# Odd layer: first weight units split ahead of the tokens, two projections side by side, the rest of the stage reordered

### What is the reference?

```python
def odd_mixer(h_lat, h_ctx, w_in, ...):
    def lru_coeffs(xc, d):
        r = sigmoid(blockdiag(xc, gate_a_w[d], gate_a_b[d]))
        i = sigmoid(blockdiag(xc, gate_x_w[d], gate_x_b[d]))
        log_a = -LRU_C * r * softplus(-lam[d])
        return exp(log_a), sqrt(-expm1(2.0 * log_a)) * (i * xc)
    def spatial_gate(u, v):          # chunks of 128 tokens, 4 groups of 128 features
        vb = layernorm(gelu(v), sg_norm_g).reshape(b, n, 128, 4, 128)
        mixed = einsum('gij,bnjgc->bnigc', sg_w, vb) + sg_b.T[:, :, None]
        return gelu(u) * mixed.reshape(b, length, 512)
    xc_c = dwconv(h_ctx @ w_in[:, :512], conv_w, conv_b, LRU_PAD_LEFT)
    xb, gb, u, v = split(h_lat @ w_in, (512, 512, 512, 512))
    xc = dwconv(xb, conv_w, conv_b, LRU_PAD_LEFT)
    for d, reverse in enumerate((False, True)):
        h_c, h_c_last = linear_scan(*lru_coeffs(xc_c, d), zero, reverse)
        h_l, _ = linear_scan(*lru_coeffs(xc, d), h_c_last, reverse)
        h_lat_dirs.append(h_l)
    y_rec = (h_lat_dirs[0] + h_lat_dirs[1]) * gelu(gb)
    return concatenate([y_rec, spatial_gate(u, v)], axis=-1) @ w_out
```

### What was edited?

- The units `xb0` to `xb2` are split at the start of the odd layer's work on ScalarE and VectorE, ahead of the norm and the token split.
- `job_pair` runs two projections together on each token piece, in both layers.
- The order of the filling changes: one projection behind every item, then two or three value tiles; all `gb` units use one slot, and the loads and splits of the units follow.
- The layer norm's gain is applied to the values before the mix, the bias after it, into `vln`; the mix stands in the item loop behind `u2`, and the product with `u` is made by feature group, in place in `uS`. The product with `gb` is made in place in `HL`, behind each pair of items.
- The output projection reads its input from these places (`mixed_tile`), `hN` lies elsewhere in the odd layer, and four of the first expert units are loaded later.

```diff
@@ -149,7 +149,8 @@
-        hN = [R_H[:, 8192 + D * i:8192 + D * (i + 1)].rearrange("p (k t) -> p k t", k=KC) for i in range(2)]
+        hN = [[region[:, a + D * i:a + D * (i + 1)].rearrange("p (k t) -> p k t", k=KC) for i in range(2)]
+              for region, a in ((R_H, 8192), (R_M, 10240))]
@@ -164,8 +165,8 @@
-        sgb = R_M[:, 14848:15360].rearrange("p (g n) -> p g n", g=4)
-        cat1 = R_C[:, 0:8192].rearrange("p (k t) -> p k t", k=KC)
+        sgain = R_M[:, 14848:15360]
+        sgb = R_M[:, 14336:14848].rearrange("p (g n) -> p g n", g=4)
@@ -230,9 +231,9 @@
-                     ("w0", O_V, 1), ("w1", O_V + P, 2), ("gb0", O_GB, 0), ("w2", O_V + 2 * P, 1), ("w3", O_V + 3 * P, 2),
-                     ("gb1", O_GB + P, 0), ("gb2", O_GB + 2 * P, 1), ("gb3", O_GB + 3 * P, 2),
-                     ("u0", O_U, 0), ("u1", O_U + P, 1), ("u2", O_U + 2 * P, 2), ("u3", O_U + 3 * P, 0)]
+                     ("w0", O_V, 1), ("w1", O_V + P, 2), ("gb0", O_GB, 0), ("gb1", O_GB + P, 0), ("gb2", O_GB + 2 * P, 0),
+                     ("gb3", O_GB + 3 * P, 0), ("w2", O_V + 2 * P, 1), ("w3", O_V + 3 * P, 2),
+                     ("u0", O_U, 0), ("u1", O_U + P, 0), ("u2", O_U + 2 * P, 1), ("u3", O_U + 3 * P, 2)]
@@ -254,15 +255,15 @@
-        fill = [[("v", i) for i in range(6)], [("v", 6), ("v", 7), ("gb", 0)],
-                [("v", i) for i in range(8, 14)], [("v", 14), ("v", 15), ("gb", 1)],
-                [("gb", 2)], [("gb", 3), ("u", 0)], [("u", 1)], [("u", 2), ("u", 3)]]
+        fill = [[("gb", 0)] + [("v", i) for i in (0, 1, 2)], [("gb", 1)] + [("v", i) for i in (3, 4, 5)],
+                [("gb", 2)] + [("v", i) for i in (6, 7)], [("gb", 3)] + [("v", i) for i in (8, 9, 10)],
+                [("u", 0)] + [("v", i) for i in (11, 12, 13)], [("u", 1)] + [("v", i) for i in (14, 15)],
+                [("u", 2)] + [("mix", t) for t in range(TL)], [("u", 3)]]
         for it in range(8):
             odd_order += [("ga", it), ("gx", it)] + fill[it]
-        split_behind = {("xb", 0): ["xb3"], ("xb", 1): ["w0"], ("xb", 2): ["w1"], ("xb", 3): ["gb0"], ("v", 7): ["w2", "w3"],
-                        ("gb", 0): ["gb1"], ("v", 15): ["gb2", "gb3"], ("gb", 1): ["u0"], ("gb", 2): ["u1"],
-                        ("gb", 3): ["u2"], ("u", 0): ["u3"]}
-        odd_jobs = [(k, i, T if k in ("xb", "ga", "gx") else LAT, "act") for k, i in odd_order if k != "v"]
+        split_behind = {("xb", 1): ["xb3", "w0"], ("xb", 2): ["w1"], ("xb", 3): ["gb0"], ("v", 2): ["gb1"], ("v", 5): ["gb2"],
+                        ("v", 7): ["gb3"], ("ga", 3): ["w2", "w3"], ("v", 10): ["u0"], ("v", 13): ["u1"], ("ga", 6): ["u2", "u3"]}
+        odd_jobs = [(k, i, T if k in ("xb", "ga", "gx") else LAT, "act") for k, i in odd_order if k not in ("v", "mix")]
...
@@ -577,6 +576,24 @@
+        def job_pair(pe, j, u, h_from):
+            banks_free(pe, j)
+            banks_free(pe, j + 1)
+            pe.wait_ge(weight_low_done, u + 2)
+            for part, (c0, cn) in enumerate(SPLIT):
+                for k in range(KC):
+                    pe.wait_ge(h_low_done, h_from + KC * part + k + 1)
+                    for x in range(2):
+                        o = wide((j + x) % 2, T)[:, c0:c0 + cn]
+                        wh = whigh[slot_of[u + x]].rearrange("p (k n) -> p k n", k=KC)
+                        wl = wlow[slot_of[u + x]].rearrange("p (k n) -> p k n", k=KC)
+                        pe.matmul(o, wh[:, k, :], tokens_of(R_Hr, k, c0, cn), start=(k == 0), stop=False)
+                        pe.matmul(o, wl[:, k, :], tokens_of(R_Hr, k, c0, cn), start=False, stop=False)
+                        ins = pe.matmul(o, wh[:, k, :], tokens_of(R_Cr, k, c0, cn), start=False, stop=(k == KC - 1))
+                        if part == len(SPLIT) - 1 and k == KC - 1:
+                            ins.then_inc(job_done, 1)
@@ -603,8 +620,8 @@
-            for j in range(3):
-                job(pe, j, j, h_from=0 if j == 0 else None)
+            job_pair(pe, 0, 0, 0)
+            job(pe, 2, 2)
...
@@ -1192,25 +1209,34 @@
+        def mixed_tile(l, i):
+            if l == 0:
+                return [(0, KC, cat[:, :, i * P:(i + 1) * P])]
+            return [(0, 4, HL[:, :, i * P:(i + 1) * P])] + \
+                   [(k, k + 2, region[:, KC * LAT:KC * T].rearrange("p (g t) -> p g t", g=2)[:, :, i * P:(i + 1) * P])
+                    for k, region in ((4, R_H), (6, R_C))]
         def act_tile_high(act, l, i):
-            src = (cat, cat1)[l]
...
-                    act.wait_ge(spatial_gate_applied, TL)
+                    act.wait_ge(spatial_gate_applied, TL + 4)
             if i >= 2:
                 act.wait_ge(projected, NT * l + i - 1)
-            nc.scalar.copy(cathi[i % 2], src[:, :, i * P:(i + 1) * P]).then_inc(mixed_high_done, 1)
+            for k0, k1, src in mixed_tile(l, i):
+                ins = nc.scalar.copy(cathi[i % 2][:, k0:k1, :], src)
+            ins.then_inc(mixed_high_done, 1)
         def dve_tile_low(dve, l, i):
-            src = (cat, cat1)[l]
             dve.wait_ge(mixed_high_done, NT * l + i + 1)
-            nc.vector.tensor_tensor(catlo[l][:, :, i * P:(i + 1) * P], src[:, :, i * P:(i + 1) * P], cathi[i % 2],
-                                    ALU.subtract).then_inc(mixed_low_done, 1)
+            for k0, k1, src in mixed_tile(l, i):
+                ins = nc.vector.tensor_tensor(catlo[l][:, k0:k1, i * P:(i + 1) * P], src, cathi[i % 2][:, k0:k1, :], ALU.subtract)
+            ins.then_inc(mixed_low_done, 1)
...
@@ -1352,9 +1378,17 @@
-                if 1 <= i <= 6:
-
+                if l == 0 and 1 <= i <= 6:
                     load_first_unit(sp, l, i - 1)
+                if l == 1 and 1 <= i <= 2:
+                    load_first_unit(sp, l, i - 1)
+                if l == 1 and i == 7:
+                    sp.wait_ge(mixed_low_done, NT + TL)
+                    for u in (2, 3, 4):
+                        load_first_unit(sp, l, u)
+                if l == 1 and i == nt:
+                    sp.wait_ge(logits_done, NT + TL)
+                    load_first_unit(sp, l, 5)
...
@@ -1938,18 +1972,20 @@
-                else:
-                    job(pe, j, index[f"{kind}{b}"], h_from=len(MODULATED) if (kind, b) == ("xb", 0) else None)
+                elif kind == "mix":
+                    pe.wait_ge(v_normed, TL)
+                    if b >= 2:
+                        pe.wait_ge(spatial_gate_applied, b - 1)
+                    for g in range(4):
+                        ins = pe.matmul(ps[:, 6 + b % 2, g * P:(g + 1) * P], vln[:, b, g * P:(g + 1) * P], sgwT[:, g, :],
+                                        start=True, stop=True)
+                    ins.then_inc(spatial_mixed, 1)
+                elif (kind, b) == ("xb", 0):
+                    job_pair(pe, j, index["xb0"], len(MODULATED))
+                    j += 2
+                elif (kind, b) != ("xb", 1):
+                    job(pe, j, index[f"{kind}{b}"])
                     j += 1
-
-            pe.wait_ge(v_normed, TL)
-            for t in range(TL):
-                if t >= 2:
-                    pe.wait_ge(spatial_gate_applied, t - 1)
-                for g in range(4):
-                    ins = pe.matmul(ps[:, 6 + t % 2, g * P:(g + 1) * P], vln[:, t, g * P:(g + 1) * P], sgwT[:, g, :],
-                                    start=True, stop=True)
-                ins.then_inc(spatial_mixed, 1)
...
@@ -1969,14 +2007,14 @@
-            for name in ("xb0", "xb1", "xb2"):
-                act_weight_high(act, index[name])
...
+                if kind == "mix":
+                    continue
@@ -2016,20 +2054,22 @@
+                        if d == 1 and c == 2:
+                            act.dma_start(sgb, I["od_sg_b"].rearrange("l g i -> (l g) i").partition_broadcast(P)).then_inc(odd_weights_loaded, 16)
...
+            for name in ("xb0", "xb1", "xb2"):
+                dve_weight_low(dve, index[name])
...
-            for name in ("xb0", "xb1", "xb2"):
-                dve_weight_low(dve, index[name])
@@ -2043,13 +2083,31 @@
-                            own.do(nc.vector.reciprocal(vsd[:, 8 + a:8 + z], vsd[:, a:z]))
+                            dve.wait_ge(odd_weights_loaded, 64)
+                            nc.vector.reciprocal(vsd[:, 8 + a:8 + z], vsd[:, a:z])
                             for t in range(a, z):
-                                nc.vector.tensor_scalar(vln[:, t, :], vln[:, t, :], vmv[:, 2 * t:2 * t + 1],
-                                                        vsd[:, 8 + t:9 + t], ALU.subtract, ALU.mult).then_inc(v_normed, 1)
+                                ins = nc.vector.scalar_tensor_tensor(out=vln[:, t, :], in0=vln[:, t, :], scalar=vmv[:, 2 * t:2 * t + 1],
+                                                                     in1=sgain, op0=ALU.subtract, op1=ALU.mult)
+                            own.do(ins)
+                            for t in range(a, z):
```

(65 more changed lines are left out.)

### Where does the old version spend its time?

How to read it: one execution, slowest core, us unless ns; L and a number is a source line. 1 busy time by engine, 2 the same in 40 slices (tenths; PEclk the granted TensorE clock), 3 DMA queues, 4 the chain that set the end, 5 groups by cost and what they waited for, 6 DMA issues and landing times.

```text
span 2750.2 us, 33784 instructions
## 1 busy us (share of the span) xinstructions
PE 2413.2 (88%) x13000; PEld 1838.5 (67%) x13000; DVE 1798.6 (65%) x1998; ACT 1419.8 (52%) x1409; POOL 186.3 (7%) x220
## 2 busy tenths in 40 slices
PE   4899999779958999999999947879793799999994
PEld 2687777658816666666666636766583688888883
DVE  5522222554467888888888755455647699999995
ACT  6400102653415666666666552566242577777774
POOL 0000000000000110101111000000000111111100
PEclk9899999789959999999999978989896899999997
DMA  6014443205475788878878740110251799999995
GB/s 231 23 53 139 150 142 138 101 17 180 146 265 188 288 287 302 289 286 294 301 282 292 277 129 27 35 27 23 98 209 69 269 379 392 390 389 390 390 384 190
DMA packets 186850, 582.08 MB, mean 212 GB/s; under 512 B 13192, under 2 KB 57984, under 8 KB 180352
## 3 DMA queue, kind: packets, MB, share of 16 engines
q1 hardware_dynamic: 171488, 526.43, 51.1%
q0 software_dynamic: 12192, 48.24, 6.4%
q10 hardware_dynamic: 3072, 6.03, 0.6%
HBM read 533.48 MB, written 47.19 MB: 211 GB/s over the span
## 4 chain that ended last, share of the span: by engine, by line
PE 82%; DVE 8%; ACT 5%; DMA 3%; issue 2%; SPq 0%; POOL 0%; ACTq 0%; POOLq 0%; DVEq 0%
PE ps L1469 13%; PE ps L1470 13%; PE ps L1471 13%; PE ps L1482 6%; PE ps L567 5%; PE ps L568 5%; PE ps L569 5%; PE ps L766 2%; PE ps L768 2%; PE ps L767 2%; PE ps L486 1%; PE ps L781 1%; PE ps L541 1%; PE ps L1490 1%; PE ps L586 1%
## 5 line engine op out<-in xcount | busy, mean ns | idle before, releaser
L1682 DVE TENSOR_TENSOR R_H_r<-R_M,R_W_r 128x2048 fp32r<-128x2048 f32 x336 | 762.0, 2289 | 143.8 <-ACT R_W_r L1585 143.6
L1585 ACT CAST R_W_r<-R_M 128x2048 fp32r<-128x2048 f32 x336 | 640.3, 1913 | 222.2 <-PE ps L1471 82.2
L1471 PE MATMUL ps<-R_W_r,R_C_r 128*128 128x512 f32 x1536 | 607.6, 396 | 0.0
L1469 PE MATMUL ps<-R_W_r,bc_r 128*128 128x512 f32 x1024 | 413.5, 404 | 13.2 <-DVE R_C_r L1700 9.7
L1470 PE MATMUL ps<-R_H_r,bc_r 128*128 128x512 f32 x1024 | 405.8, 396 | 0.0
L1471 PEld LDWEIGHTS ps<-R_W_r,R_C_r 128*128 128x128 f32 x1536 | 291.5, 190 | 65.4
L567 PE MATMUL ps<-R_H_r,R_W_r 128*128 128x512 f32 x728 | 270.8, 372 | 36.6 <-DVE R_W_r L882 25.1
L568 PE MATMUL ps<-R_C_r,R_W_r 128*128 128x512 f32 x728 | 264.9, 364 | 0.0
L569 PE MATMUL ps<-R_H_r,R_W_r 128*128 128x512 f32 x728 | 264.1, 363 | 0.0
L1469 PEld LDWEIGHTS ps<-R_W_r,bc_r 128*128 128x128 f32 x1024 | 194.2, 190 | 70.8 <-issue 17.2
L1470 PEld LDWEIGHTS ps<-R_H_r,bc_r 128*128 128x128 f32 x1024 | 194.5, 190 | 41.5
(11 more groups left out here) (277 smaller groups left out, 3580.0 us busy)
## 6 DMA issues: line engine op xcount, KB each, us to landing
R_M<-in_moe_w_gate SPq DMA_DIRECT2D x114, 1024.0 KB, 7.0
R_M<-in_moe_w_down SPq DMA_DIRECT2D x112, 1024.0 KB, 7.0
R_M<-in_moe_w_up SPq DMA_DIRECT2D x110, 1024.0 KB, 7.2
bc<-in_ada_w SPq DMA_DIRECT2D x24, 1024.0 KB, 5.0
R_H<-in_moe_w_up SPq DMA_DIRECT2D x18, 1024.0 KB, 9.9
R_W<-in_ada_w SPq DMA_DIRECT2D x16, 1024.0 KB, 7.5
R_H<-in_moe_w_down SPq DMA_DIRECT2D x16, 1024.0 KB, 10.2
R_H<-in_moe_w_gate SPq DMA_DIRECT2D x14, 1024.0 KB, 9.6
```

The lines of the kernel that those rows point to most:

```text
L1469: pe.matmul(o, hi[:, k, :], wh[:, kk, cs], start=(k == 0), stop=False)
L1471: ins = pe.matmul(o, lo[:, k, 0:P], wh[:, kk, cs], start=False, stop=(k == KC - 1))
L1585: nc.scalar.copy(whi[j], raw[slot + j]).then_inc(unit_high_done, 1)
L1682: nc.vector.tensor_tensor(wlo[j], raw[slot + j], whi[j], ALU.subtract).then_inc(unit_low_done, 1)
```

### How long did it take before?

| | |
|---|---|
| median of 3 runs | 2751.07 us (2750.8 to 2752.52) |
| the profiled execution, its own time | 2752.06 us |
| its span in the profile | 2750.2 us |
| busy TensorE (PE), VectorE (DVE), ScalarE (ACT) | 88%, 65%, 52% |
| granted TensorE clock, mean | 0.927 of full speed |
| chain that ended last: PE, DVE, ACT, DMA | 82%, 8%, 5%, 3% |

### What did the forecast say?

TensorE, slowest engine of the odd layer's projection stage, was taken to stand idle at both ends and twice in its middle. Odd layer 20 + 12 - 16 + 19 = 35 us, even layer 13: 48 us less, 2703 us, range 2688 to 2722.

### Did it help?

The edit saved 1.3% of the run time.

The changed kernel takes 2715.94 us (median of 4 runs, 2715.05 to 2719.05), against 2750.94 us before (4 runs). The ratio is 0.9872, with a 95% interval of 0.986 to 0.9884: 35.0 us less. The forecast was 2703 us, with a range of 2688 to 2722 us.

What follows compares the result with a forecast made beforehand.

Steps and rivals of the forecast that it cites:

- Head: Odd layer's first projections: TensorE starts near 1643 us, paced by its own matmuls; fourth projection ends 20 us earlier.
- Even layer: Even layer's token split, shared between two projections, hides most of one projection: 13 us.
- Middle: Odd layer's filling of values and projections: 12 us back from gelu waits, about 16 us lost in the last items.
- the 12 us: Odd layer's middle: 12 us back of 22.3 us gelu waits, as the first gate projection must wait for the convolution.
- The charge of 16 us: Odd layer's last two items: about 16 us lost to mix, two late weight slots and last recurrence outrunning last projection.
- The late weight slots: Odd layer's last two items: two last weight slots freed late, part of the loss of about 16 us.
- Tail: Odd layer, last gelu to first output projection: 20 us of gating moves before or beside the last projection; gain 19 us.
- Expert units loaded later: Even layer paragraph: expert units loaded later should land during the ranking, costing nothing.
- The way to the other side: ScalarE and VectorE stall behind late weight slots every item, deferred expert loads delay experts: 2760 us; chance of slower 0.04.

### Why was the prediction right in direction and 13 us too hopeful?

The main cause of the 35.0 us is the new order of the filling. Put alone into the kernel before, with its weight slots and splits, a projection at the head of each item and the values behind it gave 2729.95 against 2750.76 us, 20.8 us. While ScalarE and VectorE work on an item's recurrence, TensorE may run one projection, whose banks in PSUM (the memory that its results go to) are free, but only two value tiles, as the third must wait for ScalarE's gelu. Before, with six value tiles in a row, it waited 22.3 us for such gelus in two items, and behind each of these waits the granted clock was 0.50 to 0.54 for 5.5 us. With the order alone the waits are gone, and from the copy of the fourth projection to the last gelu the same matmuls take 7.0 us less, at a granted clock of 0.98 against 0.91. With the values first in the changed kernel TensorE waited 30.4 us for gelus, the clock fell back, and the kernel took 2750.74 us, no better than before; in that run more weight loads stood on the chain too, and how much of it is the order stays open.

The second cause is the weight split ahead of the tokens: put back behind them it cost 9.8 us. With the pairs undone the kernel took 4.8 us more. These three parts sum to 35.4 us. The spatial mix inside the stage gives nothing that can be measured (2717.7 us with it at the end of the stage, 1.8 us more), and the new form of gate and norm shortens the end of the stage by 5.0 us and lengthens what comes before by 5.8 us. That the parts add up so closely is partly chance, as each carries an error of some microseconds.

Step by step:

- **Head, up to the copy of the fourth projection, forecast 20 us, measured 5.4.** This step failed. The forecast had TensorE start near 1643 us, once the first token piece was split. It started at 1654.5 us, because ahead of its loop it waits for the transposed spatial weights, and ScalarE copies those in its program order behind 24 pieces of the token split (1638.5 to 1653.9 us). That wait was hidden before by the later weight split. With the wait moved ahead of the first value tile the pair started at 1643.46 us, the head gained 18.5 us, and the kernel took 2704.55 us, so this one wait is worth 11.4 us. That 2704.55 is so near the forecast 2703 is luck, as the errors of the other steps below happen to cancel. The Trainium skill says in "PSUM — Partial Sum Buffer", Engine vs sequencer instructions, that the queues of ScalarE and VectorE are strictly first in, first out. The trace agrees: the 0.56 us copy ran at 1653.78 us, 15.2 us after its transposes had ended.
- **Even layer, forecast 13 us, measured 3.8 in the trace** (4.3 us at its weight load; the start of the odd layer varies by some 2 us between runs of like kernels). The forecast had the split shared between two projections hide most of one. That was wrong: it can hide only the time in which TensorE stands while the split goes on. Before, one projection ran from 56.7 to 77.9 us, not to the 71.4 us that the forecast took for its end, and two more followed at 13.7 us each. A projection's matmuls alone take 13.7 us, so at most 21.2 - 13.7 = 7.5 us could be hidden, an estimate. After, the pair ran from 56.6 to 86.2 us, TensorE waited 1 us for a PSUM bank, and one projection followed.
- **Middle, up to the last gelu, forecast 12 less 16, so -4 us, measured +10.8.** The mis-sized term is the 12 us. With the order alone this stretch gained 26.6 us: the 22.3 us of waits went, the first projection waits 5.8 us for the convolution where the forecast counted some 10, other waits of TensorE for ScalarE shrank, and the clock, which the forecast counted at nothing, gave 7.0 us. The charge of 16 us came out near its size, 15.8 us beside the run with the order alone, but not for its reasons: 9.0 us are the mix inside the stage, and the other 6.8 us go with the new form of gate and norm, which the forecast didn't count there and no run has by itself. The late weight slots show little: in the last two items TensorE waits 2.7 us for a weight split and 2.8 us inside the mix, against 3.5 us before.
- **Tail, from the last gelu to the first output projection, forecast 19 us, measured 14.1** (36.7 us before, 22.6 after). The forecast took away nearly all of the 20.2 us of gating behind the last gelu. Of these 6.0 us remain, in which VectorE finishes the last item's scan, its product with `gb` and the last product with `u`; the forecast left about 1 us of it.
- **Expert units loaded later, forecast nothing, measured nothing lost:** the span behind the first output projection is 1.2 us shorter.
- **The way to the other side, 2760 us by stalls behind late weight slots,** did not come about. Loads stand on the chain of the changed kernel, two of 5.4 and 5.3 us between the fourth projection and the last gelu, but three of 4 us stood there before. With the values first and the splits moved there were four, 20.3 us together, in the run that gave back the whole gain.

So the total was inside the range partly by luck, through errors that cancel: head and even layer 24 us too high, middle 15 us too low, tail 5 us too high.

### What carries over to other kernels?

When a wait is taken away in front of an engine, list every other wait between the engine and its first instruction, and ask where each releaser stands in its own engine's program: the next one hidden behind it sets what is gained. Put work that needs nothing from a busy engine right behind the work that keeps it busy, and what needs its answer behind that. Work that shares a feeder gains at most the time the first of it stood idle. And price a wait of TensorE by the matmuls behind it too: here some 5.5 us of them ran at half the clock.

### What was not expected of the hardware?

The releaser that the profile names for a wait on several semaphores was not the one that mattered: it gave VectorE for the 16.0 us, and the copy on ScalarE that ended 0.2 us before the matmul was the cause: with that wait moved the matmul started 2.8 us behind the start of the token split, and the kernel took 2704.55 instead of 2715.94 us.

The granted clock cost a little of the head, but not through the change. From 1600 to 1640 us it was 0.58 after against 0.70 before, and eight transposes of a token tile, which take 1.1 us at 2.4 GHz and 1.98 us at 1.2 GHz, ran more often at the lower level: the norms ahead of the token split took 28.5 us instead of 26.5. The same norms took 26.3 us with the pairs undone and with the values first, which keep the weights ahead, and 28.1 us with the order alone, which keeps them behind. So it varies between runs of the same norms; what decides it stays open.

A change of ScalarE's table shows as 1.28 us between an activation that ends at 1725.37 and one that starts at 1726.67 us. The Trainium skill, "ScalarE: Activation LUTs", What ACT_TABLE_LOAD costs, has the same 1283 ns for the load and a drain of about 1380 ns beside it. The drain doesn't show between these two, 1.30 us apart; here the measurement decides.
